# Two token mixers and two expert stages: head-pair factors computed earlier, a projection moved ahead of the rotations, and a third expert tile held outside the ring

### Which function is being tuned?

```python
def block(x):                          # x: 256 tokens x 1024, float32
    x = x + even_mixer(rms_norm(x))    # RWKV-7 heads beside pooling groups
    x = x + hier_moe(rms_norm(x))      # 32 experts, 1024 -> 512 -> 1024, two per token
    x = x + odd_mixer(rms_norm(x))     # differential attention beside S5 states
    x = x + hier_moe(rms_norm(x))
    ...                                # two hybrid layers, each with a dense FFN

def even_mixer(h, ...):
    r, k, v, dw, da, dg = split(shifted(h @ w_in))
    y = rwkv7_recurrence(r, decay, k, v, -kk, kk * a)
    bonus = sum(r * k * r_k, -1) * v
    return concat([(norm(y) + bonus) * g, pool(u_pool)]) @ w_out

def odd_mixer(h, ...):
    q, k, v, u_s5 = split(h @ w_in)
    q, k = apply_rope(rms_norm(q)), apply_rope(rms_norm(k))
    o = diff_attention(q, k, v, lam)
    return concat([rms_norm(o), s5_mixer(u_s5)]) @ w_out
```

### What does the change do?

The factors of head pair zero are computed before the value projection is mixed, and the products wait for each factor separately. In the odd mixer the first half of the key projection and the last state product stand before the query's rotation, and the last output product but one before the key's second half. The tile `u0_1` of each expert stage gets a place in the arena; the gathered tokens move to the feature buffer, the transposed features are computed only on the overflow path, and the second router moves to the constants' space. The ring's order for the last expert group is rewritten, and with one chunk fewer in the ring every later chunk takes another slot.

```diff
-                order, turn = [1, 3, 4, 2, 0, 5, 1, 2, 0, 4, 5, 3], 0
+                order, turn = [2, 0, 1, 3, 4, 5, 2, 0, 1, 4, 5, 3], 0
...
-                for i in range(2):
-                    at = NA - 2 * SLOT + i * SLOT
-                    out[f"{st}_" + ("g0_3", "u0_0")[i]] = (self.AR[:, at:at + SLOT], sem(f"s_{st}_{i}"), done)
-                r = self.CS_T[:, 1440:1728] if st == "moe0" else self.AR[:, 12300:12588]
-                out[st + "_r"] = (r, sem(f"s_{st}_r"), done if st == "moe1" else None)
+                heads = "odd av3" if done == "odd z3" else done
+                for name, at, when in (("g0_3", NA - 2 * SLOT, done), ("u0_0", NA - SLOT, done), ("u0_1", NA - 3 * SLOT, heads)):
+                    out[f"{st}_{name}"] = (self.AR[:, at:at + SLOT], sem(f"s_{st}_{name}"), when)
+                r, when = (self.CS_T[:, 1440:1728], None) if st == "moe0" else (self.CS_T[:, 0:288], done and "odd roped1")
+                out[st + "_r"] = (r, sem(f"s_{st}_r"), when)
...
-    b.XGs = [buf(8, 4 * CAP) for _ in range(2)]
+    b.XGs = [K.HT[:, i:i + 4, :].rearrange("p a (b c) -> p (a b) c", b=2) for i in (0, 4)]
...
-        if q == 1:
-            features_pe(K, pe, st)
...
-            if hf == 0:
-                pe.wait_ge(*K.after(f"even chunks{hp}"))
+            ready("bF")
             pair(pe, h.bF, ar, lambda c: p[:, c * 128:(c + 1) * 128].rearrange("p (x n) -> p x n", x=2))
+            ready("kF")
...
+    decays(0)
+    proj(2)
...
+    v.tensor_copy(b.I2, b.i2).then_inc(*S.up())
+    decays(0)
+    factors(0)
+    mix(8)
+    own()
+    values(0)
+    mix(10)
+    own()
+    for j in (0, 2):
+        wait(f"even bs{j}")
+        tt(b.BON[:, j:j + 2, :], half2(K.banks[f"even bs{j}"]), b.VV[:, j:j + 2, :], MUL, f"even bs{j} read")
...
     outputs(1)
-    turn(0)
     query_key(1, 0)
     states(3)
+    turn(0)
+    outputs(2)
     query_key(1, 2)
-    outputs(2)
     squares(1)
...
```

More of the change, by code:

```diff
@@ L686, in moe_bufs @@
     b = norm_bufs(K, st)
-    buf = Area(K.AR, b.end, s5_top())
+    buf = Area(K.AR, b.end, NA - 3 * SLOT)
     b.L = buf(2, 36)
@@ L760, in turn_act @@
     scale_act(K, a, st, 1)
[L763 to L782, removed]
 def moe_pe(K, pe, st):
@@ L898, in moe_act @@
         a.activation(b.SC[u], half2(K.banks[f"{st} sT{q}"][:, 0:256]), ACT.Copy).then_inc(*S.up(f"{st} sT{q} read"))
-        if q == 1:
-            features_act(K, a, st)
         next(beside, None)
@@ L1101, in over_end @@
     e.wait_ge(dve, 3 * NE)
-    e.wait_ge(act, NE)
-    e.wait_ge(pe, 8 * NE)
+    e.wait_ge(act, 8 + NE)
+    e.wait_ge(pe, 1 + 8 * NE)
 def over_pe(K, pe, st, l, flag, hint):
@@ L1108, in over_pe @@
     with over_path(K, pe, st, "pe", flag, hint):
+        xn = norm_bufs(K, st).xn
+        for k in range(8):
+            for t in range(2):
+                r = pe.transpose(K.ps[:, k // 2, k % 2 * 256 + t * 128:k % 2 * 256 + t * 128 + 128],
+                                 xn[:, t, k * 128:(k + 1) * 128], K.par("ident", 0, 128))
+        r.then_inc(done, 1)
+        pe.wait_ge(act, 8)
         for e in range(NE):
@@ L1132, in over_act @@
     with over_path(K, a, st, "act", flag):
+        a.wait_ge(pe, 1)
+        for k in range(8):
+            a.activation(K.HT[:, k, :], K.ps[:, k // 2, k % 2 * 256:k % 2 * 256 + 256], ACT.Copy,
+                         scale=K.par("g_" + st, k)).then_inc(done, 1)
         for e in range(NE):
-            a.wait_ge(pe, 8 * e + 4)
+            a.wait_ge(pe, 8 * e + 5)
             if e:
@@ L1145, in over_dve @@
         for e in range(NE):
-            v.wait_ge(act, e + 1)
+            v.wait_ge(act, e + 9)
             v.tensor_tensor(b.hi, K.ps[:, 4:8, 0:256], b.sg, MUL).then_inc(done, 1)
             for t in range(2):
-                v.wait_ge(pe, 8 * e + 6 + 2 * t)
+                v.wait_ge(pe, 8 * e + 7 + 2 * t)
                 v.scalar_tensor_tensor(out=K.X[:, t, :], in0=K.ps[:, 2 * t:2 * t + 2, :].rearrange("p n d -> p (n d)"),
@@ L1160, in over_sp @@
             q, j = e // 4, e % 4
-            if e:
-                sp.wait_ge(pe, 8 * e)
+            sp.wait_ge(pe, 8 * e + 1)
             for part, dst in ((0, b.wg), (4, b.wu), (8, b.wd)):
@@ L1184, in even_bufs @@
     b.M = buf(14, 256)
-    b.LD, b.AA, b.GG, b.KK = (buf(4, 256) for _ in range(4))
-    b.OT, b.YT = buf(8, 256), buf(4, 256)
+    b.OT = buf(8, 256)
+    b.LD, b.AA, b.GG = (buf(4, 256) for _ in range(3))
+    kk, b.KK, b.YT = buf.at, buf(4, 256), buf(4, 256)
     b.R, b.K2, b.VV = b.M[:, 0:4, :], b.M[:, 4:8, :], b.M[:, 8:12, :]
@@ L1189, in even_bufs @@
     base = buf.at
-    b.U, b.TMP, b.TM2 = buf(18, 256), buf(4, 256), buf(4, 256)
+    b.U = buf(18, 256)
     buf.at = base
@@ L1195, in even_bufs @@
     one.bh_at, one.bh = buf.at, buf(256)
+    b.kh, one.BS, one.CS, one.VS = (buf(256) for _ in range(4))
+    shared = [buf(512)]
     b.i2_at, b.I2 = buf.at, buf(64)
-    b.kh, one.BS, one.CS, one.VS = (buf(256) for _ in range(4))
     one.B6 = buf(6, 512)
-    shared = [buf(512) for _ in range(4)]
+    late = buf.at
+    b.TMP, b.TM2 = buf(4, 256), buf(4, 256)
+    buf.at = late
+    shared += [buf(512) for _ in range(3)]
     one.late = [buf(512) for _ in range(4)]
@@ L1204, in even_bufs @@
     two.PT, two.PV, two.VS = b.R[:, 0, :], b.K2[:, 0, :], b.VV[:, 0, :]
-    two.bh_at, two.bh = 14 * 256 + 12 * 256, b.KK[:, 0, :]
+    two.bh_at, two.bh = kk, b.KK[:, 0, :]
     two.BS, two.CS = b.AA[:, 0, :], b.LD[:, 0, :]
@@ L1334, in bi, with ready @@
                 return K.AR[:, at:at + 2 * d].rearrange("p (x d) -> p x d", x=2)[:, :, 0:64]
+            def ready(x):
+                if hf == 0:
+                    pe.wait_ge(*K.after(f"even {x}{hp}"))
             p = bank(K, pe, nm + "A")
-            if hf == 0:
-                pe.wait_ge(*K.after(f"even chunks{hp}"))
+            ready("bF")
             pair(pe, h.bF, ar, lambda c: p[:, c * 128:(c + 1) * 128].rearrange("p (x n) -> p x n", x=2))
+            ready("kF")
             pair(pe, h.kF, ar, lambda c: p[:, 256 + c * 128:384 + c * 128].rearrange("p (x n) -> p x n", x=2)).then_inc(
@@ L1342, in chunks @@
             p1 = bank(K, pe, nm + "B")
+            ready("aF")
             pair(pe, h.aF, bi, lambda c: p1[:, c * 128:(c + 1) * 128].rearrange("p (x n) -> p x n", x=2))
+            ready("vF")
             split(pe, [[(h.vF[:, c, :], b.i2)] for c in range(2)], lambda c: p1[:, 256 + c * 64:320 + c * 64])
+            ready("bPF")
             split(pe, [[(h.bPF[:, c, :], b.i2)] for c in range(2)], lambda c: p1[:, 384 + c * 64:448 + c * 64]).then_inc(
                 *S.up(nm + "B"))
+        p2 = bank(K, pe, f"even C{hp}")
+        pe.wait_ge(*K.after(f"even kPF{hp}"))
         for h, hf, nm in halves:
-            p2 = bank(K, pe, nm + "C")
-            split(pe, [[(h.kPF[:, c, :], b.i2)] for c in range(2)], lambda c: p2[:, c * 64:(c + 1) * 64]).then_inc(
-                *S.up(nm + "C"))
+            r = split(pe, [[(h.kPF[:, c, :], b.i2)] for c in range(2)],
+                      lambda c: p2[:, (2 * hf + c) * 64:(2 * hf + c + 1) * 64])
+        r.then_inc(*S.up(f"even C{hp}"))
         yield
@@ L1519, in even_act, with decays @@
                          scale=K.par("pool_scale", g + gg)).then_inc(*S.up(f"even p{g} read"))
+    decay = math.exp(-0.5)
+    def decays(hp):
+        s = b.sets[hp % 2]
+        a.wait_ge(*K.after(f"even logs{hp}"))
+        a.activation(s.PV, s.PV, ACT.Exp, scale=-decay).then_inc(*S.up(f"even beside{hp}"))
+        a.activation(s.PI, s.CU, ACT.Exp, scale=decay).then_inc(*S.up(f"even inverse{hp}"))
+        a.activation(s.PT, s.CU, ACT.Exp, scale=-decay).then_inc(*S.up(f"even through{hp}"))
+    decays(0)
     proj(2)
@@ L1524, in chunks @@
         halves = [(half_bufs(s, hf), hf, f"even {hp}{hf} ") for hf in range(2)]
-        decay = math.exp(-0.5)
         def copy(dst, src, wait, *names):
@@ L1529, in copy @@
             a.activation(dst, src, ACT.Copy).then_inc(*S.up(*names))
[L1531 to L1534, removed]
+        if hp:
+            decays(hp)
         yield
@@ L1648, in even_dve, with wait, decays @@
                                op1=MUL).then_inc(*S.up("even rk"))
[L1649 to L1657, removed]
-        s = b.sets[hp % 2]
[L1659 to L1665, removed]
+    def wait(name):
+        v.wait_ge(*K.after(name))
+    def decays(hp):
+        s = b.sets[hp % 2]
         for c in range(4):
@@ L1671, in chunks, with values, factors @@
         tt(s.bh, b.KK[:, hp, :], b.AA[:, hp, :], MUL)
-        spread(s.B[3], c4(b.VV[:, hp, :]), b.mB)
-        yield
+    def values(hp):
+        spread(b.sets[hp % 2].B[3], c4(b.VV[:, hp, :]), b.mB, f"even vF{hp}")
+    def factors(hp):
+        s = b.sets[hp % 2]
         wait(f"even beside{hp}")
@@ L1682, in chunks @@
         own()
-        for i, x in enumerate((s.bh, b.kh, s.ah)):
-            spread(s.B[i], c4(x), b.mB)
+        for i, x, name in ((0, s.bh, "bF"), (1, b.kh, "kF"), (2, s.ah, "aF")):
```

(26 more changed lines are left out.)

### Where does the old version spend its time?

One profiled execution on the slowest core, in us unless ns is written; L12 is line 12 of the kernel. 1 busy time (PEld: TensorE's weight loads), 2 busy tenths in 40 slices (PEclk: granted clock), 3 DMA queues, 4 the chain that ended last, 5 costly groups with the idle time before them and its releaser, 6 DMA issues.

```text
span 2715.9 us, 37536 instructions
## 1 busy us (share of the span) xinstructions
PE 2311.1 (85%) x16430; PEld 1755.8 (65%) x16430; DVE 1263.2 (47%) x1914; ACT 941.1 (35%) x1382; POOL 2.4 (0%) x8
## 2 busy tenths in 40 slices
PE   8887866666688866666799999999999999999999
PEld 6675321211275421221299999989979999989997
DVE  2565321212185311111156568765545656866554
ACT  3123200000114100000145557745444455764543
POOL 0000000000000000000000000000000000000000
PEclk9988988888899988888899999999999999999999
DMA  6101999999916799999944453454444435334452
GB/s 276 62 1 43 419 428 428 428 427 428 427 41 250 328 428 428 428 427 427 423 159 163 152 186 128 153 186 174 183 171 162 180 132 189 144 130 170 172 186 101
DMA packets 47818, 663.18 MB, mean 244 GB/s; under 512 B 5280, under 2 KB 5536, under 8 KB 7584
## 3 DMA queue, kind: packets, MB, share of 16 engines
q1 hardware_dynamic: 47072, 657.39, 60.2%
q0 software_dynamic: 576, 3.32, 0.3%
HBM read 659.64 MB, written 1.05 MB: 243 GB/s over the span
## 4 chain that ended last, share of the span: by engine, by line
PE 56%; DMA 29%; ACT 7%; DVE 6%; issue 2%; SPq 0%; DVEq 0%; ACTq 0%
DMA ring<-w_dram 29%; PE ps L2376 7%; PE ps L2377 7%; PE ps L2378 7%; PE ps L1836 4%; PE ps L1249 2%; PE ps L841 2%; PE ps L2629 2%; PE ps L2630 2%; PE ps L2631 2%; ACT r L2353 2%; PE ps L868 2%; PE ps L3229 1%; PE ps L3231 1%; PE ps L3230 1%
## 5 line engine op out<-in xcount | busy, mean ns | idle before, releaser
L2364 DVE TENSOR_TENSOR r<-ring,r 128x1024 fp32r<-128x1024 f32 (+1 forms) x392 | 505.0, 1301 | 346.0 <-ACT r L2353 345.4
L2376 PE MATMUL ps<-r 128*128 128x256 f32 x2112 | 608.5, 288 | 15.8 <-DVE arena L2963 5.7
L2377 PE MATMUL ps<-r 128*128 128x256 f32 x2112 | 598.8, 284 | 0.0
L2378 PE MATMUL ps<-r 128*128 128x256 f32 x2112 | 598.6, 283 | 0.0
L2353 ACT ACTIVATE r<-ring 128x1024 fp32r<-128x1024 f32 (+1 forms) x392 | 429.5, 1116 | 269.3 <-PE ps L2378 132.0
L841 PE MATMUL ps<-ring,arena 128*32 128x512 f32 x1984 | 301.0, 739 | 208.4 <-DMA ring<-w_dram 205.2
L2376 PEld LDWEIGHTS ps<-r 128*128 128x128 f32 x2112 | 405.8, 192 | 23.4 <-issue 7.3
L2377 PEld LDWEIGHTS ps<-r 128*128 128x128 f32 x2112 | 406.2, 192 | 0.2
L2378 PEld LDWEIGHTS ps<-r 128*128 128x128 f32 x2112 | 406.0, 192 | 0.0
L841 PEld LDWEIGHTS ps<-ring,arena 128*32 128x32 f32 x1984 | 62.6, 123 | 436.1 <-DMA ring<-w_dram 218.8
L1048 DVE TENSOR_TENSOR arena<-ps,arena 128x512 f32<-128x512 f32 x16 | 11.1, 691 | 477.7 <-PE ps L841 477.7
(11 more groups left out here) (435 smaller groups left out, 3437.0 us busy)
## 6 DMA issues: line engine op xcount, KB each, us to landing
ring<-w_dram SPq DMA_DIRECT2D x305, 2048.0 KB, 23.7
arena<-w_dram SPq DMA_DIRECT2D x4, 2048.0 KB, 21.6
ring<-w_dram SPq DMA_DIRECT2D x4, 1024.0 KB, 5.0
cst<-w_dram POOLq DMA_DIRECT2D x2, 973.0 KB, 7.8
x<-x_dram SPq DMA_DIRECT2D x1, 1024.0 KB, 6.3
ring<-w_dram SPq DMA_DIRECT2D x2, 512.0 KB, 14.2
out_dram<-x SPq DMA_DIRECT2D x4, 256.0 KB, 2.0
ring<-w_dram SPq DMA_DIRECT2D x1, 768.0 KB, 14.9
```

The lines of the kernel that those rows point to most:

```text
L2364: v.tensor_tensor(lo, w, hi.bitcast(F32), SUB).then_inc(*S.up(f"lo {s}", *(["free " + name] if last else [])))
L2376: pe.matmul(out, hi[:, k, :], K.HH[:, k, :], start=k == 0, stop=False)
L2377: pe.matmul(out, hi[:, k, :], K.HL[:, k, :], start=False, stop=False)
L2378: r = pe.matmul(out, lo[:, k, :], K.HH[:, k, :], start=False, stop=k == 7)
```

### How fast was the old version?

| | |
|---|---|
| median of 3 runs | 2713.42 us (2712.09 to 2715.29) |
| profiled execution | 2717.73 us |
| its span | 2715.9 us |
| TensorE matmul, busy | 2311.1 us, 85% of the span |
| VectorE, busy | 1263.2 us, 47% |
| ScalarE, busy | 941.1 us, 35% |
| read from HBM | 659.64 MB |
| chain that ended last | TensorE 56%, DMA 29%, ScalarE 7%, VectorE 6% |

### What did the forecast say?

The prediction took TensorE's waits for VectorE's factors and for normalised queries to bound the mixers, and weight transfers the expert stages; 9.1 + 5.2 + 1.6 + 4.9 = 20.8 us off gave 2693 us, between 2687 and 2700 us.

### Faster or slower?

Run time went down by 1.0%.

| | before | changed |
|---|---|---|
| median of 4 runs | 2714.36 us | 2686.68 us (2685.19 to 2690.36) |
| ratio of the runs, 95% interval | | 0.9898, 0.9881 to 0.9915 |
| profiled execution | 2717.73 us | 2686.44 us |
| its span | 2715.9 us | 2684.6 us |

The account below looks back on a forecast made before the run.

Parts of the forecast that it names:

- Early factors of head pair zero: Head of the even mixer: first chunk products follow the bonus sums at 91.3 us and not at 100.46, 9.1 us.
- 9.1 us, which the chain of head pairs hands on to the end of the stage: Even mixer: the 9.1 us saved ahead of the first chunk products carry through to the end of the stage.
- Odd mixer: Half the key projection and state products fill the 8.01 us gap; its second half ends at 808.4, not 813.6: 5.2 us.
- Third expert tile: Expert stages: one more tile fills the first stage's pause, 1.6 us, and saves its whole transfer in the second, 4.9 us.
- the transposed features give nothing: Expert stages: dropping the feature transposes gains nothing under the transfers.
- Hybrid layers only start earlier: Hybrid layers: they only start earlier; the sum holds no term for them.
- The side that was ruled out: Second expert stage starts two tiles short (9.8 us), early factors delay values, odd mixer gains nothing: 2723 us; slower, chance 0.02.

Follow-up runs that it names:

- two tiles outside the ring: The changed kernel with the third tile of each expert stage back in the ring, and the ring's old order: 2694.13 us.

### Why was the prediction right in some steps and wrong on the total?

The main cause of the gain is the even mixer. Between its bonus sums and its last output products the traces show 173.86 us before and 152.52 after, 21.3 us less; the prediction had 9.1 us there. Of the 21.3 us, 9.3 stand ahead of the first products of head pair zero, 7.1 in pair one, and 4.9 in the rest of the chain of pairs. The prediction's total was 20.8 us; measured were 27.7 us, 2714.36 to 2686.68.

- **Early factors of head pair zero: right.** The prediction took the start of the first chunk products from 100.46 us to the end of the bonus sums, 9.1 us, and let the chain of pairs hand that on. From the start of the bonus sums to these products the traces need 11.0 us before and 1.7 after, 9.3 less. With the factors alone put back behind the bonus, the kernel took 2696.64 us, 10.0 more, and the trace 10.3 us more in the stretch of 21.3.
- **The step that failed: "9.1 us, which the chain of head pairs hands on to the end of the stage", as the whole of the even mixer.** It took the later pairs to run as before, only earlier. Two edits of the diff that the sum left out speed them up. The separate waits: with one wait for all factors of a pair the kernel took 2690.05 us, 3.4 more (3.9 in the trace of the stretch); TensorE stood 2.31 us ahead of pair one, which then took 33.9 us instead of 30.2. The shared bank: in the changed kernel the last products of a pair's two halves share one of the eight PSUM banks, the buffers for products, and with a bank for each half the kernel took 2693.96 us, 7.3 more (4.9 in the trace of the stretch), because a wait of 2.85 us for a bank that VectorE was reading stood in each of pairs one to three. In this stretch 10.3 + 3.9 + 4.9 = 19.1 of the 21.3 us are so accounted for; with late factors and one wait together the trace loses 15.9, and with the bank's 4.9 that is 20.8. The losses do not add exactly, nor do those of the five runs with one part put back: 10.0 + 3.4 + 7.3 + 2.6 + 7.4 = 30.7 us, where the whole change gives 27.7.
- **How a wait costs more than itself.** Pair one took 37.3 us in the kernel before and takes 30.2 now. TensorE was busy for 32.06 us and 27.94 us of it, for 323 product records in both, at a mean granted clock of 0.86 and 1.00: 4.1 of the 7.1 us are slower products and not idle time. In the kernel before, the clock read 0.50 in the 4 us from 148 us on, behind the wait of 2.85 us; half of full speed is the lower of its two levels, 1.2 and not 2.4 GHz. The Trainium skill says of this, on its page "TensorE: Matmul & The Clock Gate", section "A second HAM failure mode: psum-queue depth-cycling", that short idle times between groups of products while a kernel cycles through PSUM banks make the clock go up and down, and cost throughput. The trace with two banks agrees for pairs one and two: behind the wait of 2.85 us in pair one eight products took 2.06 us, at a clock of 0.53; in pair two the eight took 1.16 us and the clock read 0.51 just after them. In pair three the same wait left the clock at 1.00, so that such a wait does not cost the clock each time.
- **One bank can hold both halves.** The shared products are four blocks of 64 columns, 256 in all, and the trace writes products of 512 columns into one bank elsewhere (the output products, 128x512). The Trainium skill, page "PSUM — Partial Sum Buffer", section "Specifications (TRN2)", gives eight banks of 512 float32 values for each partition; that agrees with the 512-column products, and the even mixer hands out eight banks in turn.
- **Odd mixer: the waits right, the size wrong, and what there is of it in part by luck.** Half of the key projection does fill TensorE's wait of 8 us for the normalised queries, and VectorE's wait of 5.19 us for the output product is gone. The step that failed is the end of the second half of the key projection, put at the output product's end plus 7.07 us, 5.2 us earlier than before. In the trace it waits 2.83 us more, for a bank that ScalarE frees only when the queries are roped (rotated), and runs for 8.83 us. Counted from the start of the stage it ends at 84.9 us, where it ended at 85.4 before: 0.4 us earlier. Yet the next products start 2.4 us earlier, as the output product of 1.9 us no longer stands between, and the stage ends 3.5 us earlier. With the old order alone the kernel took 2689.3 us, 2.6 more, and the odd mixer in its trace 3.5 us more, where 5.2 were forecast.
- **Third expert tile: right.** It was priced at 1.6 us for the pause in the first expert stage and 4.9 us, a whole tile, in the second. The stages became 1.9 and 4.8 us shorter. Without the tile the kernel took 2694.13 us, 7.4 more; its trace shows 1.7 us of that up to the end of the first expert stage's tiles and 4.8 in the second stage. That the transposed features give nothing was right as well: with them left out, but without the tile, the two stages took what they took before.
- **Hybrid layers only start earlier: right but for their beginning.** From their first products to the end they take 1357.37 and 1357.58 us. The way there from the last expert tile became 2.3 us longer, and the second router 1.6 us shorter; no run shows the cause of either.
- **The side that was ruled out:** the kernel could have ended slower if output weights and expert tiles had been held back behind the last state product. They were not: counted from the start of the odd mixer, the first of these transfers is issued at 104.2 us, and at 106.6 before, and in both traces the transfers had paused (12 GB/s in the 4 us from 876 us on, and 4 GB/s in those from 904 before) when the second expert stage began.

### What carries over to other kernels?

When a diff touches a loop, price every edit in the body once for each turn: a wait split in six or a bank saved is a small edit in the text, and here both together were worth nearly as much in the even mixer (3.9 and 4.9 us) as the early factors (10.3 us). Where buffers are handed out in turn, count how many are taken between a buffer's use and its next one, and who reads it last; one fewer can remove a wait in every turn, as the shared bank did, and another order can add one, as in the odd mixer. Read TensorE's idle times together with the granted clock of the stretch behind them, and price the products there at the level that the rows show. Price the end of the stage, and not a step on the way to it: in the odd mixer the step moved by 0.4 us and the end of the stage by 3.5.

### What was not expected?

In the changed kernel TensorE stands still for 2.52 us on the way to the first hybrid layer, with nothing that the profile names:

```profile
1320.84 2.08 PE L630 MATMUL ps<-pp 128*128 128x512 f32 x2 [2.52 <-issue]
```

Five of the seven traces with the change or parts of it show 2.5 to 3.2 us there (2.52, 2.63, 3.17, 3.01, 2.89 us); with one wait for the factors of a pair it is 0.36 us, and with two tiles outside the ring, as in the kernel before, there is no such idle time. The three traces without the long idle time are also the three in which the second router's 32 products take 5.44 us and not 3.81. The order of the products is the same with one wait and with the separate ones, and so are the ring and the banks; they alone don't decide it. What ties the two places together stays open; no run took one of them away by itself.
